# Part of the modulation products moved from TensorE to GpSimd and ScalarE, and x loaded as one tensor

## What was changed

The 32 later tiles of `w_mod` are no longer multiplied on TensorE. They are laid out transposed, output channels on the partitions. GpSimd multiplies a tile by `silu(c)`, broadcast over the partitions (first pass), then by `silu(c_ctx)` (second pass; the 8 gate tiles of layer 1 have one pass): 56 passes. ScalarE sums each product with a copy that accumulates along the row into `late_s`, and issues the load of the tile two places on. The passes are placed evenly from the first scores of layer 0 to its first `wa` product. ScalarE and VectorE prepare the broadcast silu in the new item `silu`. x is loaded as one tensor of 896 columns instead of two of 642 and 254, and squared with one instruction per tile; buffers are rearranged to make room.

```diff
@@ -294,15 +268,12 @@
                 fill(1)
                 it += [("stack", keys, 2), ("vturn", 0)] + stacks
                 fill(3)
-                modulate()
                 blocks, n_fill = [1, 2, 3, CTX_BLK, CTX_BLK + 1], (2, 1)
             else:
                 v, k = self.tile("v", 1, 0), self.tile("k", 1, 0)
                 keys = k[0][1]
                 qs = [queries(pair) for pair in range(3)]
                 it += [("added", 0, 0), wo[KT - 3][1], ("stat", 1, 0)]
-                while due:
-                    it.append(("modsum", due.pop(0)))
                 it += [("modv", 1, 0, 3 * KT), ("rstd", 1, 0), ("own",), wo[KT - 2][1]]
                 qs.append(queries(3))
                 it += [wo[KT - 1][1], ("added", 0, 1), ("norm", 1, 0, 0, 1)] + qs[0][0] + [("norm", 1, 0, 1, 2)]
...
             if layer == 0:
-                modulate(2 * len(firsts))
+                self.place_late()
         it += [("added", 1, 0), ("final",)]
+
+    def place_late(self):
+
+        it = self.items
+        first = next(n for n, item in enumerate(it) if item[0] == "scores")
+        end = next(n for n, item in enumerate(it) if item[0] == "slot" and item[1].kind == "wa")
+        begins, width = [], 0
+        for n in range(first, end):
+            begins.append(width)
+            width += it[n][1].parts[it[n][2]].w if it[n][0] == "slot" else BLK
+        places = []
+        self.late = []
+        for j in range(LATE):
+            t = self.new_tile("mod", int(j >= GATES), 2 * KT + j if j < GATES else j - GATES)
+            t.late = j
+            t.passes = []
+            self.late.append(t)
+        self.passes = 0
+        for t in self.late:
+            for s in range(1 if t.layer and t.i >= 2 * KT else 2):
+                t.passes.append(self.passes)
+                self.passes += 1
+        passes = [(t, s) for t in self.late for s in range(len(t.passes))]
+        for j, (t, s) in reversed(list(enumerate(passes))):
+            n = next(n for n in range(first, end) if begins[n - first] >= (j + 2) * width // (len(passes) + 4))
+            n += it[n + 1][0] == "turn"
+            it[n + 1:n + 1] = [("late", t, s)] + [("modv", 0, 2 * KT, 3 * KT)] * (t.late == GATES and s == 0)
+        n = it.index(("vturn", 0)) + 1
+        it[n:n] = [("silu",)]
+        it.insert(first, ("silued",))
...
@@ -515,7 +515,7 @@
     return list(range(KEYS // BLK)) if layer == 0 else [1, 2, 3, CTX_BLK, CTX_BLK + 1]
 
...
         o_half, o_sum = sb("o_half", [HD, 2 * BLK]), sb("o_sum", [P, BLK])
-        z1 = zone([("yS", [P, 2, CT, MIX], F32R)],
+        z1 = zone([("xa", [P, KT, KEYS], F32)],
+                  [("yS_", [P, 2, CT, MIX], F32R), ("vraw", [P, KEYS], F32), ("k_raw", [P, KEYS], F32),
+                   ("k_shuf", [P, WIN], F32), ("k_out", [P, WIN], F32)],
+                  [("yS__", [P, 2, CT, MIX], F32R), ("mraw", [P, MROW, D], F32), ("prod", [P, D], F32),
+                   ("silu_b", [P, 2, D], F32)],
                   [("yf", [P, CT, BLK], F32), ("h_own", [P, KT, BLK + 2], F32), ("x_own", [P, KT, BLK], F32),
                    ("hf1", [P, 4, LAT], F32), ("cb1", [P, BLK + 2], F32), ("cu1", [P, BLK + 2], F32),
                    ("cv1", [P, BLK], F32), ("th1", [P, BLK], F32)],
-                  [("xs", [P, KT, STORE], F32)])
-        z2 = zone([("xo", [P, KT, OUTER], F32), ("vraw", [P, KEYS], F32), ("k_raw", [P, KEYS], F32),
-                   ("k_shuf", [P, WIN], F32), ("k_out", [P, WIN], F32)], [("m", [P, KT, MIX], F32)])
+                  [("yS", [P, 2, CT, MIX], F32R), ("m", [P, KT, MIX], F32)])
         z3 = zone([("hO", [P, 2, KT, OUTER], F32R), ("mask_f", [P, 6, BLK], F32)],
                   [("prob", [P, 2, CTX_BLK * BLK], F32), ("pt", [P, 2, 2 * CTX_BLK * BLK], F32R),
                    ("q_st", [P, 2, MIX], F32R)],
...
-        SQUARES = 2 * KT - 2
+        SQUARES = KT - 1
         def sq_before(layer, j, n):
...
 
-            if t.kind == "mod":
+            if t.late is not None:
+                eng.wait_ge(late_sum, t.passes[-1] + 1)
+            elif t.kind == "mod":
                 eng.wait_ge(row_done, t.mod + 1)
...
             sp.dma_start(vec[:], vec_in).then_inc(vec_got, 16)
             for n in range(XCHUNKS):
                 k = slice(n * XK, (n + 1) * XK)
-                sp.dma_start(xs[:, k], xs_in[:, k]).then_inc(x_got[n], 16)
-                sp.dma_start(xo[:, k], xo_in[:, k]).then_inc(x_got[n], 16)
+                sp.dma_start(xa[:, k], xa_in[:, k]).then_inc(x_got[n], 16)
             for t in plan.tiles:
-                load(t)
+                if t.raw == plan.silu_before:
+                    sp.dma_start(silu_b[:], sil_in).then_inc(silu_got, 16)
+                if t.late is None:
+                    load(t)
                 if t.raw == plan.tables_after:
                     sp.dma_start(cos_s[:], cos_in).then_inc(tab_got, 16)
                     sp.dma_start(sin_s[:], sin_in).then_inc(tab_got, 16)
@@ -841,6 +851,16 @@
                 pool.affine_select(out=mat[:], in_=mat[:], compare_op=ALU.not_equal, fill=1.0,
                                    base=0, pattern=[[-1, P]], channel_multiplier=1)\
                     .then_inc(const_ready, 1)
+            pool.wait_ge(late_silu, 1)
+            for t in plan.late:
+                wait_raw(pool, t)
+                for s, n in enumerate(t.passes):
+                    if s == 0 and t.late:
+                        pool.wait_ge(late_sum, plan.late[t.late - 1].passes[0] + 1)
+                    if s == 0:
+                        pool.tensor_tensor(prod[:], raw_tile(t), silu_b[:, s], ALU.mult).then_inc(late_mul, 1)
+                    else:
+                        pool.tensor_tensor(raw_tile(t), raw_tile(t), silu_b[:, s], ALU.mult).then_inc(late_mul, 1)
 
 
...
-                if kind == "square":
+                if kind == "silu":
+
+                    act.wait_ge(silu_got, 16)
+                    act.wait_ge(v_turned, V_ROUNDS[0])
+                    act.wait_ge(st_lo, plan.find("k", 0, 0).parts[2].stack + 1)
+                    act.activation(mraw[:], silu_b[:], ACT.Tanh, scale=0.5).then_inc(late_tanh, 1)
+                elif kind == "silued":
+
+                    act.wait_ge(late_silu, 1)
+                    for t in plan.late[:MROW]:
+                        act.dma_start(raw_tile(t), wt[t.raw]).then_inc(raw_got[t.slot], 16)
+                elif kind == "late":
+                    t, s = item[1:]
+                    act.wait_ge(late_mul, t.passes[s] + 1)
+                    to = prod[:] if s == 0 else raw_tile(t)
+                    act.activation(to, to, ACT.Copy, accum_out=late_s[:, t.late, s:s + 1]).then_inc(late_sum, 1)
+                    if s == len(t.passes) - 1 and t.late + MROW < LATE:
+                        after = plan.late[t.late + MROW]
+                        if s:
+                            act.wait_ge(late_sum, t.passes[s] + 1)
+                        act.dma_start(raw_tile(after), wt[after.raw]).then_inc(raw_got[after.slot], 16)
+                elif kind == "square":
 
                     k = item[1]
                     if k == KT - 1:
                         continue
-                    act.wait_ge(x_got[k // XK], 32)
+                    act.wait_ge(x_got[k // XK], 16)
                     to = squares(k)
                     wait(act, sq_used, k - 2)
-                    act.activation(to[:, 0:STORE], xs[:, k, :], ACT.Square).then_inc(sq_ready, 1)
-                    act.activation(to[:, STORE:KEYS], xo[:, k, :], ACT.Square).then_inc(sq_ready, 1)
+                    act.activation(to, xa[:, k, :], ACT.Square).then_inc(sq_ready, 1)
                 elif kind == "stat":
 
...
                 s = 1 if col == MAIN else 0
                 dve.scalar_tensor_tensor(out=to[:, 0:w],
-                                         in0=(x1 if layer else xs if name == "x" else xo)[:, k, col:col + w],
+                                         in0=x1[:, k, col:col + w] if layer else xa[:, k, a:a + w],
                                          scalar=mod_a[:, layer, k, s:s + 1], in1=acc[:, a:a + w],
                                          op0=ALU.mult, op1=ALU.mult).then_inc(xn_ready, 1)
 
...
@@ -1237,14 +1277,17 @@
             dve.wait_ge(silu_ready, 1)
             for at, item in enumerate(plan.items):
                 kind = item[0]
-                if kind == "square" and item[1] == KT - 1:
+                if kind == "silu":
+                    dve.wait_ge(late_tanh, 1)
+                    dve.scalar_tensor_tensor(out=silu_b[:], in0=mraw[:], scalar=1.0, in1=silu_b[:],
+                                             op0=ALU.add, op1=ALU.mult).then_inc(late_silu, 1)
+                elif kind == "square" and item[1] == KT - 1:
 
                     k = item[1]
-                    dve.wait_ge(x_got[k // XK], 32)
+                    dve.wait_ge(x_got[k // XK], 16)
                     to = squares(k)
                     dve.wait_ge(sq_used, k - 2)
```

(97 more changed lines are left out.)

11 lines of the change are left out of this document (removed).

## The program it belongs to

```python
for l in range(DEPTH):
    mod_x = einsum('bd,de->be', silu(c), w_mod[l]) + b_mod[l]
    shift_x, scale_x, gate_x = split(mod_x, 3)
    mod_c = einsum('d,de->e', silu(c_ctx), w_mod[l]) + b_mod[l]
    shift_c, scale_c, gate_c = split(mod_c, 3)
    hx = rms_norm(x, norm_w[l]) * (1.0 + scale_x) + shift_x
    hc = rms_norm(ctx, norm_w[l]) * (1.0 + scale_c) + shift_c
    px, pc = project(hx, w_in[l]), project(hc, w_in[l])
    attn_x = latent_attention(q_x, k_x, v_x, k_c, v_c, attn_sink[l])
    out_x = mixer_output(px, attn_x, conv_w[l], w_a_out[l], w_b_out[l], w_o[l])
    if l == 0:
        ctx = ctx + gate_c * out_c
    x = x + gate_x * out_x
return rms_norm(x, final_norm_w)
```

## Baseline

| | |
|---|---|
| median of 3 runs | 702.58 us (702.0 to 779.16) |
| the profiled execution: its own time | 702.95 us |
| its span on the slowest core | 701.3 us (cores 698.8 to 701.3) |
| granted TensorE clock, cores | 0.985 to 0.991 |
| TensorE busy | 662.8 us, 95% |
| VectorE busy | 382.6 us, 55% |
| ScalarE busy | 262.4 us, 37% |
| GpSimd busy | 1.7 us, 0% |

### Profiler output for the unedited kernel

How to read it: one execution, slowest core, us unless ns; L and a number is a source line. 1 busy time by engine, 2 the same in 40 slices (tenths; PEclk the granted TensorE clock), 3 DMA queues, 4 the chain that set the end, 5 groups by cost and what they waited for, 6 DMA issues and landing times.

```text
span 701.3 us, 15283 instructions; the slowest of 8 cores (698.8 to 701.3 us)
## 1 busy us (share of the span) xinstructions
PE 662.8 (95%) x5344; PEld 638.7 (91%) x5344; DVE 382.6 (55%) x856; ACT 262.4 (37%) x583; POOL 1.7 (0%) x11
## 2 busy tenths in 40 slices
PE   3799999999999999999999999999999969999996
PEld 1588999999999999999999999999999969999995
DVE  0355877657557667565554532335443687655323
ACT  4444753434342534344243322124321535333212
POOL 0000000000000000000000000000000000000000
PEclk9979999999999999999999999999999999999999
DMA  8964220412312212302323594433153207966661
GB/s 230 341 189 176 80 103 31 146 37 70 121 52 100 83 61 72 111 31 91 131 87 116 178 329 185 150 122 120 53 185 126 91 11 231 285 225 212 202 220 31
DMA packets 26617, 94.91 MB, mean 135 GB/s; under 512 B 2864, under 2 KB 4528, under 8 KB 26416
## 3 DMA queue, kind: packets, MB, share of 16 engines
q1 hardware_dynamic: 26400, 91.32, 39.0%
q10 hardware_dynamic: 144, 2.63, 1.2%
HBM read 93.41 MB, written 0.52 MB: 134 GB/s over the span
## 4 chain that ended last, share of the span: by engine, by line
PE 80%; DVE 8%; issue 4%; ACT 3%; DMA 2%; SPq 1%; DVEq 1%; ACTq 0%
PE pp L1532 18%; PE pp L1534 17%; PE pp L1533 17%; PE pp L1542 10%; PE pS L1680 3%; PE pM L1571 2%; PE pS L1666 2%; DMA xo<-xo_in 2%; PE pS L1667 2%; PE pp L1691 2%; PE pp L1692 2%; DVE hf L1164 1%; PE pS L1571 1%; PE pp L1621 1%; PE pp L1626 1%
## 5 line engine op out<-in xcount | busy, mean ns | idle before, releaser
L1532 PE MATMUL pp<-hS,ws 128*128 128x256 f32 (+2 forms) x768 | 240.9, 314 | 5.3 <-DVE hS L1185 3.0
L1534 PE MATMUL pp<-hS,ws 128*128 128x256 f32 (+2 forms) x768 | 238.0, 310 | 0.0
L1533 PE MATMUL pp<-hS,ws 128*128 128x256 f32 (+2 forms) x768 | 237.5, 309 | 0.0
L1532 PEld LDWEIGHTS pp<-hS,ws 128*128 128x128 f32 x768 | 144.9, 189 | 9.3 <-issue 9.3
L1533 PEld LDWEIGHTS pp<-hS,ws 128*128 128x128 f32 x768 | 145.5, 189 | 0.0
L1534 PEld LDWEIGHTS pp<-hS,ws 128*128 128x128 f32 x768 | 145.3, 189 | 0.0
L1152 DVE TENSOR_TENSOR ws<-raw,ws 128x1024 fp32r<-128x1024 f32 x48 | 58.6, 1220 | 11.7 <-ACT ws L854 11.5
L854 ACT ACTIVATE ws<-raw 128x1024 fp32r<-128x1024 f32 x48 | 50.6, 1054 | 27.4 <-PE pp L1534 27.2
L1023 ACT ACTIVATE tg<-pp 128x384 f32<-128x384 f32 (+2 forms) x48 | 18.4, 384 | 99.2 <-PE pp L1534 73.0
L1450 DVE TENSOR_TENSOR pt<-pS,pt 128x512 fp32r<-128x512 f32 (+1 forms) x56 | 31.4, 608 | 21.2 <-ACT pt L1077 21.2
L1532 PE MATMUL pp<-yS,ws 128*128 128x256 f32 (+1 forms) x128 | 40.2, 314 | 0.0
(11 more groups left out here) (206 smaller groups left out, 1021.4 us busy)
## 6 DMA issues: line engine op xcount, KB each, us to landing
raw<-wt SPq DMA_DIRECT2D x99, 512.0 KB, 4.6
mid<-wt SPq DMA_DIRECT2D x34, 512.0 KB, 6.6
more<-wt SPq DMA_DIRECT2D x29, 512.0 KB, 4.6
xs<-xs_in SPq DMA_DIRECT2D x4, 642.0 KB, 9.1
x<-xs_in ACTq DMA_DIRECT2D x1, 2568.0 KB, 16.9
early<-wt SPq DMA_DIRECT2D x2, 512.0 KB, 18.5
xo<-xo_in SPq DMA_DIRECT2D x4, 254.0 KB, 10.7
out<-h_own SPq DMA_DIRECT2D x2, 256.0 KB, 2.5
```

The source lines that it names most:

```text
L1532: pe.matmul(o, hi, a[:, 0, k, c], start=first, stop=False)
L1533: pe.matmul(o, hi, a[:, 1, k, c], start=False, stop=False)
L1534: last = pe.matmul(o, lo, a[:, 0, k, c], start=False, stop=end)
```

## On the chip

Slower: a run takes 10.5% more time than it did.

The changed kernel takes 775.31 us (median of 4 runs, 773.72 to 783.1) against 703.12 us before (4 runs). The ratio is 1.1055, 95% interval [1.0959, 1.1151]: slower by 9.6 to 11.5%, where 691.5 us was forecast.

The account below looks back on a forecast made before the run. TensorE was taken to bound the kernel at full clock from layer 0's first scores to the output projections. A 20 us gain gave 682.5 us; 7 us of step waits and 2 us preparing silu(c) made 691.5 us, range 682 to 707.

Parts of the forecast that it names:

- The gain: TensorE, layer 0: 512 row-product records leave it (17.3 us); with sums, waits and start 20 us, giving 682.5 us.
- the shorter start: Kernel start: one squaring per tile of x in place of two, slightly shorter; counted within the 20 us gain.
- a margin of 1.3 us: Attention step: last probabilities ready at 197.39 us, transposes start at 198.71 us; a 1.07 us pass ahead uses it up.
- The 7 us that had been charged: Attention steps: 0.35 us for each of 20, for ScalarE's passes or VectorE operations held behind multiplies.
- VectorE held: Attention steps: a VectorE operation held behind a GpSimd multiply uses up the 1.3 us margin; within 0.35 us per step.
- the exclusion: SBUF: a GpSimd operation reading SBUF and a VectorE operation with two SBUF inputs exclude each other; no run showed it.
- the prediction's slower case: Softmax chain: every VectorE operation waits for whole 2.4 us multiplies, ScalarE's queue blocks; 40 us, near 722 us; slower 0.10.

## Afterwards

### Why the prediction was wrong

**The cause.** While GpSimd multiplies two tensors in SBUF, VectorE's operations with two SBUF inputs don't finish until that multiply does: in one step of the changed kernel `negm`, `sinkin` and `rsum`, three small operations of the softmax, took 1.50, 2.23 and 1.32 us in place of 0.16 us each, and each ended within 0.03 us of a multiply's end. The softmax of an attention step has several such operations in a row, each a fraction of a microsecond of work, and each can meet a multiply of 2.4 us. With the multiplies cut to 64 of 1024 columns, and all else kept, the kernel took 692.8 us in place of 775.3, so the multiplies cost 82 us; with ScalarE's passes cut in the same way, and the multiplies whole, it took 771.5 us. With GpSimd kept busy nearly as long by writes alone, `sinkin` was back at 0.16 us (2.26 us at most in the changed kernel) and the kernel took 713.8 us: long writes cost some 20 us, and the reading is the larger part of the 82. The Trainium skill (SBUF — State Buffer, Who interferes with whom) states this: a two-input VectorE operation shares its second read port with GpSimd's reads, not with its writes, and the one that comes second waits for the whole instruction. The traces agree on each point: 0.16 to 2.26 us against a multiply, 0.16 us against memsets. The same section of the Trainium skill says that a VectorE `tensor_scalar` in a two-port mode contends with GpSimd. `prob`, the `tensor_scalar` that scales the probabilities, fits that with 1.14 us against memsets in place of 0.56; the traces don't show in which mode it runs.

**The gain: right, a little large.** The prediction expected 20 us from the products that leave TensorE and the shorter start. With GpSimd and ScalarE cut to 64 columns each, 685.6 us remained: 17.6 us less than before, with TensorE busy 18.3 us less (644.5 against 662.8 us).

**ScalarE: right in size.** The prediction feared that passes of about 1.07 us ahead of the exponentials use up a margin of 1.3 us, the time between the last probabilities and the transposes that read them. With the multiplies cut, the passes cost 7.3 us (692.8 against 685.6 us), and TensorE's wait for the probabilities grew by 5.3 us (2.3 to 7.6). The 7 us that had been charged were meant for ScalarE's passes and VectorE's waits together, so that the numbers meet is luck.

**VectorE held: the step that failed.** The prediction named the exclusion, had GpSimd's time nearly right (137 us at most expected; 144.2 us measured, of which some 131 are 56 multiplies at 2.34 us, the shortest, and the rest their own waits), and then charged 0.35 us for each of 20 attention steps, 7 us, for every wait of the softmax. Measured, VectorE's busy time between the first scores and the first `wa` product (the output projection that ends the passes) rose by 73.4 us (128.9 to 202.3), and that stretch holds 13 or 14 softmaxes, not 20. Two things were missed. First, the prediction weighed one wait per step against the margin of 1.3 us, but the chain can meet a multiply at every link, since GpSimd starts the next one as the held operation ends, as in the step with 1.50, 2.23 and 1.32 us one after the other. The softmax's own operations grew by some 26 us in all, 2 us a softmax. Second, the other 47 us lie mostly on VectorE's other operations with two SBUF inputs, such as `ws`, the low part of a weight tile (39.8 against 26.8 us), and `szb`, the gating of the attention's output (12.2 against 3.8 us), for which nothing was charged, and a softmax that stands behind them in the queue is late as well. Nor was there much room for both engines: 56 multiplies take 131 us, and of VectorE's 129 us of work in the kernel before some 60 are operations with two SBUF inputs, together 191 us of a stretch that lasted 197 us.

**The clock: left out.** Both the sum and the prediction's slower case, in which every operation of the softmax waits for whole multiplies (722 us), kept TensorE at the full clock. It fell to 0.74 and 0.75 between 150 and 300 us on the slowest core, between the two levels of 1.2 and 2.4 GHz (0.5 and 1.00), after TensorE had begun to wait in each step. Against the kernel with both engines cut to 64 columns the slowest core's span is 88.6 us longer (772.1 and 683.5 us): TensorE's busy time grew by 40.4 us (644.5 to 684.9) for the same 4826 instructions, and its idle time by 48.2 us. The two aren't independent, since work at a lower clock fills waits that would otherwise stand idle. Core 0 of the changed kernel, with a mean clock of 0.948, still needed 763.1 us, 80.3 us more than with both engines cut; there the idle time grew by 59.1 us and the busy time by 21.2 us. So most of the loss is VectorE's lateness itself, though no run held the clock fixed to show it. Some of the clock's share is paid after the passes: from the first `wa` product to the end the changed kernel took 400 us, and with both engines cut 390.5 us. That the clock can fall without GpSimd's load was seen in one run: with the maximum of the scores taken three times and the multiplies cut short, it stood at 0.81 and below from 160 to 250 us on the slowest core, averaged 0.91 to 0.93 on six of the eight, and the kernel took 754.8 us. On the other two cores it averaged 0.97 although TensorE waited longer for the probabilities there. What decides whether it falls stays open.

**The range.** It ended at 707 us, with 7 us charged for all waits of the attention. The case in which every link waits was put at 40 us (722 us), outside the range and without a lower clock, and all of "slower" at a chance of one in ten. What should have widened it is VectorE's list of operations with two SBUF inputs: small ones in series such as `sinkin` and `negm`, 0.16 us each and each exposed to a whole multiply, and the long ones ahead of them.

### What to carry to other kernels

Before elementwise work goes to an idle GpSimd, list what VectorE does in the same stretch by where its inputs lie: an operation with two SBUF inputs can be held for a whole GpSimd instruction that reads SBUF, however small it is, and a chain of them can pay at each link. Add the time of these operations to GpSimd's and compare the sum with the stretch (191 of 197 us here), and compare the waits of a chain with its margin, and not with the engines' busy shares. Cutting the GpSimd instructions in four shortened the longest `sinkin` from 2.26 to 0.60 us but won back only 18 of 72 us; a stretch in which nothing tight runs on VectorE is the place to look for first, which wasn't tried here.

### What the runs showed of the hardware that was not expected

- The clock can stay low long after the waits. In the changed kernel the last multiply starts at 369 us, and from 380 to 430 us the clock is still 0.81 with TensorE busy 50 of 50 us; it is back at 1.00 from 440 to 450 us. With each multiply in four pieces it was still 0.81 at 450 to 500 us, the last piece having started at 340 us.
- Cores of one run differ. With the memsets in place of the multiplies, core 0 ran at a mean clock of 0.938 (711.8 us) and core 6 at 0.984 (703.8 us), with the same program and much the same GpSimd time (133.4 and 132.0 us between 100 and 360 us). TensorE waited less for `prob` on core 0 (11.8 us) than on core 6 (16.6 us). What picks the cores was not found.
- VectorE holds GpSimd too: a multiply takes 2.33 us at the least and up to 3.38 us: that one started at 324.32 us, while VectorE's `ws` (two SBUF inputs) was at work until 325.45 us.
